# Part of the weighted sum over gathered v rows goes from VectorE to TensorE, and the last block is unrolled

**Trace summary.** One profiled execution on the slowest core, in us unless ns is written; L12 is line 12 of the kernel. 1 busy time (PEld: TensorE's weight loads), 2 busy tenths in 40 slices (PEclk: granted clock), 3 DMA queues, 4 the chain that ended last, 5 costly groups with the idle time before them and its releaser, 6 DMA issues.

```text
span 2703.3 us, 12534 instructions
## 1 busy us (share of the span) xinstructions
PE 1254.0 (46%) x3291; PEld 550.3 (20%) x3291; DVE 1813.1 (67%) x2183; ACT 194.5 (7%) x354; POOL 1029.1 (38%) x570
## 2 busy tenths in 40 slices
PE   7989999998999999989400000000000000000000
PEld 1334444444444444444200000000000000000000
DVE  4456761325122222147799999899999989899999
ACT  0110000001111100111100000000000000000000
POOL 0000001010000000004787766676666658666871
PEclk9999999999999999989755555555555555555555
DMA  9779987672233346638899999989988989889994
GB/s 363 280 273 375 364 340 242 224 242 87 95 131 137 136 156 239 228 106 315 353 422 422 421 372 376 392 363 369 373 367 360 373 339 416 347 360 378 417 370 184
DMA packets 187439, 818.25 MB, mean 303 GB/s; under 512 B 12282, under 2 KB 16379, under 8 KB 119082
## 3 DMA queue, kind: packets, MB, share of 16 engines
q0 software_dynamic: 80368, 566.43, 52.0%
q1 hardware_dynamic: 101904, 241.35, 24.1%
q10 hardware_dynamic: 5098, 9.68, 1.0%
HBM read 810.02 MB, written 7.40 MB: 302 GB/s over the span
## 4 chain that ended last, share of the span: by engine, by line
DVE 45%; issue 4%; DMA 1%; POOL 1%; DVEq 0%; POOLq 0%
DVE arena L1109 21%; DVE arena L1096 18%; DVE arena L1065 1%; DVE arena L1062 1%; DVE arena L1063 1%; DVE arena L1064 1%; DVE arena L1061 1%; DMA arena<-in_peer_u_dram,arena 1%; POOL arena L1045 1%; DVE arena L1087 0%; DVE arena L1088 0%; DVE arena L1089 0%; DVE arena L1076 0%; DVEq L170 0%; DVE arena L1484 0%
## 5 line engine op out<-in xcount | busy, mean ns | idle before, releaser
L260 PE MATMUL psA<-arena 128*128 128x512 f32 x2304 | 1002.9, 596 | 7.9 <-PEq L275 3.4
L1045 POOL DMA_INDIRECT arena<-in_peer_u_dram,arena x256 | 526.0, 2055 | 323.5 <-DVE arena L1109 192.2
L1109 DVE SCALAR_TENSOR_TENSOR arena<-arena 128x2048 f32<-128x2048 f32 x256 | 602.2, 2352 | 13.7 <-DMA arena<-in_peer_v_dram,arena 3.4
L1096 DVE CUSTOM_DVE_ANT_0 arena<-arena 128x2048 f32<-128x2048 f32 x256 | 569.8, 2288 | 45.8 <-issue 24.1
L260 PEld LDWEIGHTS psA<-arena 128*128 128x128 f32 x2304 | 437.1, 191 | 559.7 <-issue 555.5
L1045 POOL DMA_INDIRECT arena<-in_peer_v_dram,arena x256 | 469.9, 1836 | 129.3 <-issue 74.7
L1162 POOL DMA_DIRECT2D arena<-mod_rows x4 | 2.2, 540 | 435.9 <-PE psA L260 435.9
L763 DVE SCALAR_TENSOR_TENSOR arena<-arena,cols 128x1024 f32<-128x1024 f32 x120 | 154.1, 1285 | 13.8 <-DMA arena<-in_w_mod_dram 3.9
L1003 DVE COPY arena<-psB 128x128 f32<-128x128 f32 x16 | 4.7, 292 | 189.3 <-PE psB L980 189.3
L780 DVE TENSOR_TENSOR arena<-arena 128x1024 f32<-128x1024 f32 x6 | 7.3, 1224 | 161.1 <-DMA arena<-shifted 161.1
L695 POOL MEMSET arena<- 3x1024 f32 x1 | 0.9, 942 | 295.6 <-DVEq L768 295.6
(11 more groups left out here) (204 smaller groups left out, 948.7 us busy)
## 6 DMA issues: line engine op xcount, KB each, us to landing
arena<-in_w_in_dram SPq DMA_DIRECT2D x40, 2048.0 KB, 8.0
arena<-in_w_mod_dram SPq DMA_DIRECT2D x64, 1024.0 KB, 8.3
arena<-in_w_mod_dram SPq DMA_DIRECT2D x16, 2048.0 KB, 14.9
arena<-in_w_o_dram SPq DMA_DIRECT2D x8, 2048.0 KB, 8.2
arena<-in_peer_w_q_dram SPq DMA_DIRECT2D x8, 2048.0 KB, 8.0
arena<-in_w_hy_out_dram SPq DMA_DIRECT2D x4, 2048.0 KB, 7.9
arena<-in_w_da_out_dram SPq DMA_DIRECT2D x4, 2048.0 KB, 7.8
arena<-shifted POOLq DMA_DIRECT2D x12, 512.0 KB, 5.2
```

The source lines that it names most:

```text
L260: last = nc.tensor.matmul(psA[0:left(k).shape[1], b % 4, :], left(k), ring[:, n % RING, k, :], start=begins and k == 0, stop=ends and k == ...
L1045: return nc.gpsimd.indirect_dma_start(out=dst, out_offset=None, in_=table, in_offset=bass.IndirectOffsetOnAxis(ap=rows[:, par, j:j + 1], a ...
L1096: return nc.vector.tensor_tensor_reduce(row, row, h[:, t, :], 1.0, 0.0, ALU.mult, ALU.add, dots[:, par, j:j + 1])
L1109: return nc.vector.scalar_tensor_tensor(total, row, wgt[:, par, j:j + 1], total, ALU.mult, ALU.add)
```

**Starting point.**

| | us |
|---|---|
| three runs | 2697.93, 2706.59, 2704.49 |
| median | 2704.49 |
| span of the profiled execution | 2703.3 |
| VectorE busy in it | 1813.1 (67%) |
| TensorE busy in it | 1254.0 (46%) |
| POOL busy in it | 1029.1 (38%) |
| ScalarE busy in it | 194.5 (7%) |

**Computes.**

```python
q = (hx @ w_q).reshape(n, PEER_HEADS, 2, PEER_DK_HALF)          # 8 heads
s = jnp.einsum('nhpd,phkd->nhpk', q, keys)
# per head: the 16 best of 16 x 16 pairs of keys -> idx (n, heads, 16), scores top_s
g = jax.nn.softmax(top_s.astype(jnp.float32), axis=-1)
act = jax.nn.gelu(jnp.einsum('nd,nhkd->nhk', hx, u_tab[idx]), approximate=False)
wgt = (g * act.astype(jnp.float32)).astype(hx.dtype)
return jnp.einsum('nhk,nhkd->nd', wgt, v_tab[idx])
```

**Modification.** Of the 16 v rows of a head, VectorE keeps five (2, 5, 8, 11, 14). The other eleven go to TensorE: ScalarE makes for each a 128x128 diagonal matrix of the weights (identity times weight per partition; a ring of 8 in `arena`), and TensorE multiplies it by the slot, four products of 512 columns each into the four banks of `psA` (first group) or `psB` (second group), and adds up there over all heads of the group. At the end of a group VectorE adds PSUM and `total`. The u gather of a slot now waits for its own user of the head before (`added` or `multiplied`), the v gather for its dot (`dotted`). On VectorE `weigh` comes ahead of `choose`, and `choose` also waits until all products of the head before are done. The normalisation of the first group (`finish(0)`) stands between `choose` and the adds of head 8. All four engines' lists are written out without loops.

```diff
@@ -62,6 +62,9 @@
 KH = 8
 RING = 4
 SLOTS = 16
+DIAGS = 8
+ROWS_BY_VECTOR = (2, 5, 8, 11, 14)
+ROWS_BY_TENSOR = (0, 1, 3, 4, 6, 7, 9, 10, 12, 13, 15)
 LOWEST = -3.0e38
 TWO_PI_HI = 6.28125
 TWO_PI_LO = 2.0 * math.pi - 6.28125
@@ -1039,6 +1042,7 @@
             sem("s_iota"), sem("rows_chosen"), sem("s_gathers"), sem("best_ready"), sem("exp_done"), sem("dots_ready"), sem("gelu_done"),
             sem("weigh_order"), sem("choose_order"), sem("s_step"))
         TOP_LINKS = 27
+        WEIGH_LINKS = 3
 
         def gather(table, par, j, dst):
 
@@ -1098,7 +1102,7 @@
         def weigh(v, head, par):
 
             v.wait_ge(exp_done, head + 1)
-            ch = Chain(v, weigh_order, head * 3)
+            ch = Chain(v, weigh_order, head * WEIGH_LINKS)
             ch.link(nc.vector.reciprocal(e_sum[:, par, 1:2], e_sum[:, par, 0:1]))
             ch.link(nc.vector.tensor_scalar(e_g[:, par, :], e_g[:, par, :], e_sum[:, par, 1:2], None, ALU.mult))
             v.wait_ge(gelu_done, head + 1)
@@ -1406,84 +1410,108 @@
 
         with ExitStack() as st:
             slots = at(0, SLOTS, D)
-            rs = at(200, 4)
+            diag = at(200, DIAGS, P)
+            rs = small[:, 8:12]
             s_slot = [sem(f"s_slot{i}") for i in range(SLOTS)]
-            slot_used, result_order, s_out, s_done = sem("slot_used"), sem("result_order"), sem("s_out"), sem("s_done")
+            dotted, added, multiplied, diag_ready = sem("dotted"), sem("added"), sem("multiplied"), sem("diag_ready")
+            result_order, s_out, s_done = sem("result_order"), sem("s_out"), sem("s_done")
             block = st.enter_context(nc.Block())
             ALL = TT * PEER_HEADS
-
+            N_VEC, N_TEN = len(ROWS_BY_VECTOR), len(ROWS_BY_TENSOR)
+
+            def u_landed(head):
+                return 32 * (head - 1) + 16
+
+            def v_landed(head):
+                return 32 * (head - 1) + 32
+
+            def all_added(head):
+                return N_VEC * head
+
+            def all_multiplied(head):
+                return N_TEN * head
 
             @block.gpsimd
             def _(pool):
-                pool.sem_inc(slot_used, SLOTS)
-
-                def gather_head(head, par):
+                for head in range(1, ALL):
+                    par = head % 2
                     pool.wait_ge(rows_chosen, head + 1)
-                    pool.sem_inc(s_gathers, 1)
-                    for table in (u_tab, v_tab):
-                        for j in range(TOPK):
-
-                            pool.wait_ge(slot_used, (head - 1) * 2 * TOPK + (TOPK if table is v_tab else 0) + j + 1)
-                            pool.sem_inc(s_gathers, 1)
-                            gather(table, par, j, slots[:, j, :]).then_inc(s_slot[j], 16)
-
-                with pool.Fori(0, ALL // 2 - 1) as pair:
-                    gather_head(2 * pair + 1, 1)
-                    gather_head(2 * pair + 2, 0)
-                gather_head(ALL - 1, 1)
+                    for j in range(TOPK):
+                        if head > 1 and j in ROWS_BY_VECTOR:
+                            pool.wait_ge(added, all_added(head - 2) + ROWS_BY_VECTOR.index(j) + 1)
+                        elif head > 1:
+                            pool.wait_ge(multiplied, all_multiplied(head - 2) + ROWS_BY_TENSOR.index(j) + 1)
+                        gather(u_tab, par, j, slots[:, j, :]).then_inc(s_slot[j], 16)
+                    for j in range(TOPK):
+                        pool.wait_ge(dotted, TOPK * (head - 1) + j + 1)
+                        gather(v_tab, par, j, slots[:, j, :]).then_inc(s_slot[j], 16)
 
             @block.scalar
             def _(act):
-                with act.Fori(0, ALL // 2 - 1) as pair:
-                    for head, par in ((2 * pair + 1, 1), (2 * pair + 2, 0)):
-                        softmax_terms(act, head, par)
-                        gelu(act, head, par)
-                softmax_terms(act, ALL - 1, 1)
-                gelu(act, ALL - 1, 1)
+                for head in range(1, ALL):
+                    par = head % 2
+                    softmax_terms(act, head, par)
+                    act.wait_ge(dotted, TOPK * head)
+                    nc.scalar.activation(act_[:, par, :], dots[:, par, :], ACT.Gelu).then_inc(gelu_done, 1)
+                    act.wait_ge(weigh_order, WEIGH_LINKS * (head + 1))
+                    for i, j in enumerate(ROWS_BY_TENSOR):
+                        n = all_multiplied(head - 1) + i
+                        if n >= DIAGS:
+                            act.wait_ge(multiplied, n - DIAGS + 1)
+                        nc.scalar.activation(diag[:, n % DIAGS, :], ident[:], ACT.Copy,
+                                             scale=wgt[:, par, j:j + 1]).then_inc(diag_ready, 1)
+
+            @block.tensor
+            def _(pe):
+                for head in range(1, ALL):
+                    t = head // PEER_HEADS
+                    begins = head in (1, PEER_HEADS)
+                    ends = head in (PEER_HEADS - 1, ALL - 1)
+                    for i, j in enumerate(ROWS_BY_TENSOR):
+                        n = all_multiplied(head - 1) + i
+                        pe.wait_ge(diag_ready, n + 1)
+                        pe.wait_ge(s_slot[j], v_landed(head))
+                        for c in range(D // N):
+                            last = nc.tensor.matmul((psA, psB)[t][:, c, :], diag[:, n % DIAGS, :], slots[:, j, c * N:(c + 1) * N],
+                                                    start=begins and i == 0, stop=ends and i == N_TEN - 1)
+                        last.then_inc(multiplied, 1)
 
             @block.vector
             def _(v):
-                def one_head(head, t, par, last=False):
-
-                    before = (head - 1) * 2 * TOPK
-                    for j in range(TOPK):
-                        v.wait_ge(s_slot[j], (head - 1) * 32 + 16)
-                        dot(slots[:, j, :], t, par, j).then_inc(slot_used, 1)
-                    v.wait_ge(slot_used, before + TOPK + SLOTS)
-                    v.sem_inc(dots_ready, 1)
-                    if not last:
-                        choose(v, head + 1, 1 - par)
-                    weigh(v, head, par)
-                    for j in range(TOPK):
-                        v.wait_ge(s_slot[j], (head - 1) * 32 + 32)
-                        add_row(slots[:, j, :], par, j).then_inc(slot_used, 1)
-                        v.wait_ge(slot_used, before + TOPK + j + 1 + SLOTS)
-
                 end = Chain(v, result_order)
-                for t in range(TT):
-                    if t == 0:
-
-                        with v.Fori(0, PEER_HEADS // 2 - 1) as pair:
-                            one_head(2 * pair + 1, t, 1)
-                            one_head(2 * pair + 2, t, 0)
-                        one_head(PEER_HEADS - 1, t, 1)
-                    else:
-                        end.link(nc.vector.memset(total, 0.0))
-                        with v.Fori(t * PEER_HEADS // 2, (t + 1) * PEER_HEADS // 2 - 1) as pair:
-                            one_head(2 * pair, t, 0)
-                            one_head(2 * pair + 1, t, 1)
-                        one_head((t + 1) * PEER_HEADS - 2, t, 0)
-                        one_head((t + 1) * PEER_HEADS - 1, t, 1, last=True)
-
+
+                def finish(t):
+                    v.wait_ge(multiplied, all_multiplied((t + 1) * PEER_HEADS - 1))
                     ss, r, tmp = rs[:, 0:1], rs[:, 1:2], rs[:, 2:3]
                     res = x1[:, t, :]
                     sq = h[:, t, :]
+                    by_tensor = (psA, psB)[t][:].rearrange("p a n -> p (a n)")
+                    end.link(nc.vector.tensor_tensor(total, by_tensor, total, ALU.add))
                     end.link(nc.vector.tensor_tensor_reduce(sq, total, total, 1.0, 0.0, ALU.mult, ALU.add, ss))
                     end.link(nc.vector.tensor_scalar(ss, ss, 1.0 / D, EPS, ALU.mult, ALU.add))
                     rsqrt(nc, end, ss, r, tmp)
                     end.link(nc.vector.scalar_tensor_tensor(total, total, r, g2_row, ALU.mult, ALU.mult))
                     end.link(nc.vector.tensor_tensor(res, res, total, ALU.add))
                     v.sem_inc(s_done, 1)
+
+                for head in range(1, ALL):
+                    t, par = head // PEER_HEADS, head % 2
+                    for j in range(TOPK):
+                        v.wait_ge(s_slot[j], u_landed(head))
+                        dot(slots[:, j, :], t, par, j).then_inc(dotted, 1)
+                    weigh(v, head, par)
+                    if head + 1 < ALL:
+
+                        v.wait_ge(multiplied, all_multiplied(head - 1))
+                        choose(v, head + 1, 1 - par)
+                    if head == PEER_HEADS:
+                        finish(0)
+                        end.link(nc.vector.memset(total, 0.0))
+                    for i, j in enumerate(ROWS_BY_VECTOR):
+                        v.wait_ge(s_slot[j], v_landed(head))
```

(3 more changed lines are left out.)

**After the run.** Faster: a run takes 5.0% less time than it did.

The changed kernel takes 2568.6 us (median of four runs, 2566.14 to 2572.85) against 2705.1 us before (median of four): a ratio of 0.9504, with a 95% interval of 0.9485 to 0.9522. The forecast was 2564 us. The profiled execution took 2569.54 us with a span of 2567.0 us; the kernel before had 2703.3.

What follows compares the result with a forecast made beforehand. VectorE bounds the kernel, with DMA next and binding after the change. 464 gathers x 2.485 us after 1383.78, plus output, bring TensorE's end to 2545; plus 2.7 and 15.0 gives span 2562.7, median 2564 us; range 2540 to 2640.

Steps and rivals of the forecast that it cites:

- The 10 us of headroom per head: Last block, heads 1 to 15: 32 gathers take 79.5 us of a head's 89.6, so at most 150 us in all.
- Theory A: Last block, from the experiments: DMA transfers set the pace after the change, VectorE before; the gain comes from VectorE's relief.
- 60.7 us: VectorE's time per head after the change: 16 dots of 2.21 us, 13.4 for choose and weigh, five adds of 2.387.
- The loops: VectorE's loop ends in the last block: their 24.1 us go too, but most of VectorE's saving becomes waiting for u rows.
- the start at half clock: TensorE's eleven rows per head: 4 to 8 us at half clock at each head's start, 2 to 4 us lost.
- the half-clock rival: TensorE's rows in the last block stay at half clock throughout: 85.4 us per head, 2677 us in all; chance 0.07.
- The queue: DMA gathers in the last block: the queue never runs dry, with some 20 to 30 us of room.
- the 13.6 forecast for choose: Last block: the next head's first u gathers wait for choose, now behind weigh, until 13.6 us after the last dot.
- The sum: Unchanged up to head 1's u15 dot at 1383.78, then 464 gathers, first output, TensorE's end and closing work: span 2562.7 us.
- The PSUM sum: VectorE's new addition of PSUM and `total` behind TensorE's last product: 2.7 us.
- the tail: The kernel's end behind the last addition, as before the change: 15.0 us.

**Why the prediction was right, point by point.**

**What bounds.** Right, and shown from both sides: take gathers away and the heads move together by their time, take the adds away altogether and the heads stay as far apart, double TensorE's work and TensorE takes over. The 10 us of headroom per head that the earlier trace rows gave was all there was: 90.2 us from head to head became 80.5. By Theory A the crossing lay at 12.9 rows on VectorE (79.5 less 48.8, by 2.387 us); the runs put it between twelve and fourteen.

**VectorE.** 60.7 us were forecast; the stretch of 80 us shows 58.86 busy.

**The loops.** The prediction gave them no price once the transfers bind, and this was wrong, though the sum did not show it: it hid their 24.1 us under the transfers. Without the other parts of the change the unrolling gives 32 us, and with transfers binding still some 14 us (17 between the medians 2581.1 and 2564.5). It made no error in the total, because the change contains the unrolling and the sum was made for a queue that never stops. A change with the eleven rows alone, loops kept, would by this have been forecast some 14 us too fast.

**TensorE.** 88 records in 40.20 us where 37.8 and 2 to 4 for the start at half clock were forecast:

```profile
1382.85 40.20 PE L1475 MATMUL psA<-arena 128*128 128x512 f32 x88 [70.37 <-ACT arena L1461]
```

The stretches at its start (columns as in the earlier trace rows, the clock is the third number from the end):

```profile
1382.00:1386.00 4.00, 3.15 (x4) 1.51 (x5) 2.91 (x14) 2.50 (x9) 3.09 (x4) 0.50 1.00 416
1386.00:1390.00 4.00, 4.00 (x9) 1.67 (x8) 2.94 (x13) 0.40 (x1) 3.09 (x4) 0.89 1.02 426
1390.00:1394.00 4.00, 4.00 (x11) 1.75 (x10) 3.35 (x12) 0.40 (x1) 3.07 (x4) 1.00 1.01 422
```

Four records in the first 4 us, eleven in the third. The clock is 1.2 GHz for about 4 us, then 2.4, and 2.4 us are lost per head. The Trainium skill, "TensorE: Matmul & The Clock Gate", Loop structure matters more than you think, has a loop that waits for a transfer ahead of its matmuls run cold; the trace agrees for the start of each burst alone, and TensorE's waits for v rows inside a burst (11 in all, 5.1 us together) did not bring the clock down: around the longest, 1.31 us ahead of 1984.16, it is granted at 1.00. So the half-clock rival had the fall right and its length wrong. A diagonal takes 0.387 us, between the bounds of 0.22 and 0.54, and eight that follow each other take 2.44 us, 0.30 each.

**The queue.** It never ran dry from head 1's last dot up to the last transfers: 1.01 from 1345 to 2540. POOL's first u gather of a head left 11.55 us behind its last v gather, close to the 13.6 forecast for choose, and the transfers did not stop for it:

```profile
1474.93 2.80 POOL L1049 DMA_INDIRECT arena<-in_peer_u_dram,arena  x1 [11.55 <-DVE arena L1094]
```

finish(0) was covered: from head 8 to head 9 are 82.9 us, 80.4 and the 2.5 of the output.

**The sum, term by term.** The dot of u15 of head 1 starts at 1379.51, 4.3 us earlier than before. From there to the dot of u15 of head 15 at 2506.10 are 1126.6 us, 80.47 per head; 14 x 79.5 + 2.5 = 1115.5 were forecast, 11.1 too few. That is the one term of weight that was mis-sized, by 1%. TensorE ends at 2549.6 instead of 2545, which is 2.2 us less than the shift of the last dot gives (-4.3 + 11.1 = 6.8). The PSUM sum took 2.29 us, not 2.7, and the rest is the tail:

```profile
2549.66 2.29 DVE L1489 TENSOR_TENSOR arena<-psB,arena 128x2048 f32<-128x2048 f32 x1 [3.93 <-PE psB L1475]
```

-4.3 + 11.1 - 2.2 - 0.4 = 4.2: the span is 2567.0 where 2562.7 was forecast. The mechanism was right, but that the total is this close has some luck in it: the gathers' 11.1 us too few were met by 6.9 us that went the other way, 4.3 of them at the start, which was not forecast and differs from run to run.

**Rates.** The Trainium skill, "DMA: Bandwidth & Descriptors", Specifications, has 358 GB/s for a core; the trace disagrees, over nearly the whole block now: 420 GB/s for 1195 us.

**What to carry to other kernels.**

Before taking work off the busiest engine, read how busy the next one is in the same stretch, and how fast it is where nothing holds it up. That difference is the most that can be gained, whatever is moved, and here four moved rows reach it within some 5 us of eleven. Loops belong in the sum even when the engines that run them have time to spare. TensorE in bursts of 40 us with pauses of 40 us is costed at 1.2 GHz for the first few microseconds of each burst; here that was 2.4 us per burst.

**What the runs showed of the hardware that was not expected.**

**The transfers end unevenly.** Stretches at the end of the changed kernel:

```profile
2528.00:2532.00 4.00, 4.00 (x10) 1.71 (x9) 2.35 (x1) 0.00 (x0) 0.00 (x0) 1.00 1.00 416
2532.00:2536.00 4.00, 4.00 (x11) 1.81 (x10) 0.02 (x1) 0.00 (x0) 0.00 (x0) 1.00 0.73 305
2536.00:2540.00 4.00, 4.00 (x11) 1.80 (x10) 2.33 (x1) 0.00 (x0) 0.00 (x0) 1.00 0.09 37
2540.00:2544.00 4.00, 4.00 (x10) 1.71 (x9) 0.62 (x1) 0.00 (x0) 0.00 (x0) 1.00 0.06 27
2544.00:2548.00 4.00, 4.00 (x10) 1.63 (x9) 1.73 (x1) 0.00 (x0) 0.00 (x0) 1.00 0.02 8
```

From 2536 on 0.06 to 0.09 of the DMA engines work, and 1 of 16 is 0.0625; the last gather's packets end at 2545.3. The single packets of the trace say it more sharply. From 2536.7 on no two of them overlap: one packet of 8 KB follows the other, 0.31 us each, up to 2545.3. So one engine works at a time, some 9 us behind the next to last and 12 behind the first ones to finish. The profile does not number the engines, so that it is the same one throughout, as it looks, is not shown.

A row counts as landed when its semaphore has all of its 16 steps, so an engine that is late makes every gather late. Read so, the 11.1 us of the mis-sized term, 0.8 us for each of 14 heads, are this lag. The sizes agree; that the one is the other is argued.

What holds the engine up is open. These do not, by the runs:

- ScalarE's table loads, and the form and the rows of the v gathers.
- The work on TensorE and ScalarE: the kernel before without loops and with eleven adds left out has none of it, and its heads are 80.48 us apart on average, with the share at 0.08 and 0.07 in 2540 to 2548.
- The number of gathers: with 28 per head most heads are still up to 1 us longer than 28 x 2.485 = 69.6.

The fetching of the program beside the gathers was not tried alone, but packets can be counted. Between 1379 and 2510 the changed kernel has 27 packets marked "instruction" that take 16 us together; the kernel without loops and with eleven adds left out has 19, all of 8 KB, that take 6 us, less than the 11.3 us that its heads are late. So the time of these packets by itself does not explain the lag, even if one engine carried them all.

**A block's end waited for its own transfers**, also for those that the next block alone needs: 29.56 us of VectorE in the kernel with early gathers.

**VectorE's stops at a loop's end were long**: up to 6.3 us in the kernel before and 6.1 us with eleven adds left out. There the loops cost some 14 us over the block although VectorE had time; by which way is open.
